# In-projections of three mixers as three products of split rows and weights

### What does this kernel compute?

```python
for l in range(DEPTH):                                   # DEPTH = 2
    x = x + 0.5 * swiglu(rms_norm(x, ffn_norm[l, 0]), ...)
    p = rms_norm(x, mix_norm[l]) @ w_in[l]               # 1024 x 3280
    pa, pb, pc = split_cols(p, GROUP_SPLITS)             # attention, rwkv, delta rule
    ya = dsa_attention(pa, ...)
    yb, v_first = rwkv7_time_mix(pb, ...)
    yc = gated_deltanet(pc, ...)
    x = x + jnp.concatenate([ya, yb, yc], axis=-1) @ w_out[l]
    x = x + 0.5 * swiglu(rms_norm(x, ffn_norm[l, 1]), ...)
...
fq, fk, fv, ff, gq, gk, gv, gg, ga = jnp.split(h @ w_in, offsets, axis=-1)   # 1024 x 3096
```

### Which lines change?

Split products, prepared by ScalarE and GpSimd.

Twelve slots of each mixer's in-projection are multiplied as split products; the first slot (low-rank and small columns) stays in float32. ScalarE writes the rounded slot into spare room in two halves, and GpSimd overwrites the raw slot in the ring with the rest. The normed rows go to `mixed` and the arena, ScalarE rounds them into the place of `xn`, and VectorE overwrites the rows with their rests. In the layers the delta rule's four slots now come before attention's five, which get banks 5 to 7, and TURNS is a new list. In the second mixer the rounded weights lie over `xT`, which is stored to DRAM and loaded back.

```diff
+IN_ORDER = (0, 1, 2, 3, 9, 10, 11, 12, 4, 5, 6, 7, 8)
-RWKV_ROOM = 11268
+RWKV_ROOM = 11272
 TURNS = (
-    "p3 r p2 r2 p r p r p r2 p r7 p r3 p r p r p r6 p r2 p r6 p r p r p r s p r p r8 d r8 s r2 s r4 s "
+    "p3 r p r p2 r p r2 p r4 p r5 p r d r2 d p r p r d r4 p3 r d2 r p r2 p d2 r p r d r p r2 p r p r "
...
+                    e.wait_ge(*dve.at("res", (DEPTH - 1, 1), 1, norm_order["mix2"][-1]))
+                    e.dma_start(x_aside, xT).then_inc(x_saved, 16)
...
+        def three(high, k, low):
+            whole, rest = (w.rearrange("p (k n) -> p k n", k=KC) for w in (high, ring_r[:, k % RING, :]))
+            return lambda c: ((whole[:, c], x_hi[:, c, :]), (whole[:, c], low[c]), (rest[:, c], x_hi[:, c, :]))
+
+        def by_channel_split(e, parts, order, c0, out):
+            for i, c in enumerate(order):
+                for m, (w, x) in enumerate(parts(c)):
+                    made = e.matmul(out, w[:, c0:c0 + P], x, start=i == 0 and m == 0, stop=i == KC - 1 and m == 2)
+            return made
+
+        def by_token_split(e, parts, order, n, out, tile):
+            for i, c in enumerate(order):
+                for m, (w, x) in enumerate(parts(c)):
+                    made = e.matmul(out, x[:, tile * P:(tile + 1) * P], w[:, 0:n], start=i == 0 and m == 0,
+                                    stop=i == KC - 1 and m == 2)
+            return made
...
+        SPLIT_SLOTS = [(1 + n, P_RKV + 2 * n) for n in range(3)] + [(4 + n, P_QKVZ + 2 * n) for n in range(4)] + [
+            (8 + n, P_ATT + 2 * n) for n in range(5)]
...
+            for n, first in SPLIT_SLOTS:
+                k = at + n
+                parts = three(high_of(N, n), k, N.low)
+                for half in range(2):
+                    i = first + half
+                    out = out_of(i)
+                    if first < P_ATT or half == 0:
+                        e.wait_ge(*pool.at("in_low", k, half if first < P_ATT else 1))
+                    if n == 1 and half == 0:
+                        e.wait_ge(*dve.at("rows_low", l))
+                    if first < P_ATT:
+                        made = by_channel_split(e, parts, order, half * P, out[:, :])
+                    else:
+                        for t in range(2):
+                            made = by_token_split(e, parts, order, 256, out[:, 256 * t:256 * t + 256], 2 * half + t)
+                    made.then_inc(*pe.step(("in", l, i), *([("slot", k)] if half else [])))
+                    yield
+
+        def split_in_act(e, N, n):
+            k = N.at + n
+            e.wait_ge(*there(k))
+            if n >= 4:
+                e.wait_ge(*pe.at("slot", k - 2))
+            for half in range(2):
+                e.activation(half_slot(high_of(N, n), half), half_slot(ring[:, k % RING, :], half), ACT.Copy).then_inc(
+                    *act.step(("in_high", k, half)))
+
+        def split_in_pool(e, N, n):
+            k = N.at + n
+            for half in range(2):
+                e.wait_ge(*act.at("in_high", k, half))
+                raw = half_slot(ring[:, k % RING, :], half)
+                e.tensor_tensor(half_slot(ring_r[:, k % RING, :], half), raw, half_slot(high_of(N, n), half).bitcast(F32), ALU.subtract).then_inc(
+                    *pool.step(("in_low", k, half)))
+
+        def rows_high_act(e, N):
+            for c in norm_order[N.tag]:
+                e.wait_ge(*dve.at("normed", N.tag, c))
+                e.activation(x_hi[:, c, :], N.rows[c], ACT.Copy).then_inc(*act.step(("rows_high", N.key, c)))
+
+        def rows_low_dve(e, N):
+            for i, c in enumerate(norm_order[N.tag]):
+                e.wait_ge(*act.at("rows_high", N.key, c))
+                e.wait_ge(*pe.at("rows_used", N.key, c))
+                e.tensor_tensor(N.low[c], N.rows[c], x_hi[:, c, :].bitcast(F32), ALU.subtract).then_inc(
+                    *dve.step(*([("rows_low", N.key)] if i == KC - 1 else [])))
...
-        def strands_pool(e, R, D_, S):
+        def strands_pool(e, R, D_, S, N):
+            for n in range(2, 6):
+                split_in_pool(e, N, n)
             identities_pool(e, ("rwkv", R.l), R, 0, [pe.at("up", R.l, 5)])
+            for n in range(6, IN_SLOTS):
+                split_in_pool(e, N, n)
             dsa_pool(e, S, 0, 1)
...
```

More of the change, by code:

```diff
@@ L213, in build, with arena_r @@
             "p (s n) -> p s n", s=2) for m, n in enumerate(("w_hi", "w_lo")))
+        def arena_r(name, at, n):
+            return over(name, arena_at + 4 * at, n)[:, :]
+        ring_r = over("ring_r", ring_at, RING * SLOT)[:, :].rearrange("p (s n) -> p s n", s=RING)
+        x_r = over("x_r", x_at, KC * SEQ)[:, :]
         def C(name, n=None):
@@ L257, in build @@
                 slots(at, n, who)
+            sources[k + FFN_SLOTS:k + 46] = [w1_in[k + FFN_SLOTS + n] for n in IN_ORDER]
         IN_AT[2], OUT_AT[2] = two_at, two_at + 17
@@ L280, in sync_program @@
                 if k == IN_AT[2] + RING:
+                    e.wait_ge(*dve.at("res", (DEPTH - 1, 1), 1, norm_order["mix2"][-1]))
+                    e.dma_start(x_aside, xT).then_inc(x_saved, 16)
                     e.wait_ge(*dve.at("normed", "mix2", norm_order["mix2"][-1]))
                     e.dma_start(mem, mem_in).then_inc(mem_landed, 16)
+                if k == OUT_AT[2]:
+                    e.wait_ge(*pe.at("in2", G_GLA + 3))
+                    e.wait_ge(x_saved, 16 * (DEPTH + 1))
+                    e.dma_start(xT, x_aside).then_inc(x_back, 16)
                 for l in range(DEPTH):
@@ L396, in norm_act, with norm_dve @@
             root_act(e, tag, bank[7])
-        def norm_dve(e, tag, gains):
+        def norm_dve(e, tag, gains, rows=None):
             root_dve(e, tag)
@@ L401, in norm_dve @@
             for c in norm_order[tag]:
-                e.scalar_tensor_tensor(out=xn[:, c, :], in0=xT[:, c, :], scalar=gains[:, c:c + 1], in1=bank[7][:, :],
+                out = xn[:, c, :] if rows is None else rows[c]
+                e.scalar_tensor_tensor(out=out, in0=xT[:, c, :], scalar=gains[:, c:c + 1], in1=bank[7][:, :],
                                        op0=ALU.mult, op1=ALU.mult).then_inc(*dve.step(("normed", tag, c)))
@@ L871, in identities_pool, with rows_room @@
                     *pool.step(*([("identities", tag, part)] if i else [])))
-        P_LORA, P_SMALL, P_RKV, P_ATT, P_QKVZ = 0, 1, 2, 8, 18
-        def projections_pe(e, l):
-            at = IN_AT[l]
+        P_LORA, P_SMALL, P_RKV, P_QKVZ, P_ATT = 0, 1, 2, 8, 16
+        SPLIT_SLOTS = [(1 + n, P_RKV + 2 * n) for n in range(3)] + [(4 + n, P_QKVZ + 2 * n) for n in range(4)] + [
+            (8 + n, P_ATT + 2 * n) for n in range(5)]
+        P_LAST = P_ATT + 9
+        def rows_room(key, tag, at, rows, first, high):
+            N = Room()
+            N.key, N.tag, N.at = key, tag, at
+            N.rows = [mixed[:, c, :] for c in rows[0]] + [arena[:, a:a + SEQ] for a in rows[1]]
+            N.low = [x_lo[:, c, :] for c in rows[0]] + [arena_r(f"rest{key}_{a}", a, SEQ) for a in rows[1]]
+            N.first, N.high = arena_r(f"first{key}", first, SLOT), high
+            return N
@@ new lines, in high_of, with layer_rows, second_rows @@
+        def high_of(N, n):
+            return N.first if n == 1 else N.high[n % 2]
+        def layer_rows(l, S, D_):
+            at = S.turned_at
+            return rows_room(l, ("mix", l), IN_AT[l], (range(4), (at + 2 * SLOT, at + 2 * SLOT + SEQ, S.late_at,
+                             S.late_at + SEQ)), D_.qk_at, [arena_r(f"high{l}_{n}", at + n * SLOT, SLOT) for n in range(2)])
+        def second_rows(G):
+            return rows_room(DEPTH, "mix2", IN_AT[2], (range(4, 8), range(CROSS_AT, ARENA, SEQ)), G.att_at, [
+                x_r[:, n * SLOT:(n + 1) * SLOT] for n in range(2)])
@@ L880, in out_of, with half_slot, projections_pe @@
+        def half_slot(ap, half):
+            return ap.rearrange("p (k h n) -> p k h n", k=KC, h=2)[:, :, half, :]
+        def projections_pe(e, l, N):
+            at, order = IN_AT[l], norm_order["mix", l]
             def out_of(i):
-                if i >= 3:
+                if i >= P_ATT + 3 or P_RKV < i < P_ATT:
                     e.wait_ge(*act.at("in", l, i - 3))
-                return bank[2 + i % 3]
+                elif i == P_RKV:
+                    e.wait_ge(*act.at("in", l, P_SMALL))
+                return bank[5 + (i - P_ATT) % 3] if i >= P_ATT else bank[2 + i % 3]
+            w = columns(at)
@@ L885, in projections_pe @@
             e.wait_ge(*there(at))
-            by_chunk(e, ("mix", l), lambda c, n: (columns(at)[:, c, P:2 * P], xn[:, c, :]), [out_of(0)[:, :]]).then_inc(
-                *pe.step(("in", l, 0)))
-            yield
-            e.wait_ge(*dve.at("normed", ("mix", l), norm_order["mix", l][-1]))
+            for i, c in enumerate(order):
+                e.wait_ge(*dve.at("normed", ("mix", l), c))
+                e.matmul(bank[2][:, :], w[:, c, P:2 * P], N.rows[c], start=i == 0, stop=i == KC - 1)
```

(132 more changed lines are left out.)

21 lines of the change are left out of this document (14 added, 7 removed), and 14 rows, old and new, of the table TURNS.

### What does the profiler show before the change?

One profiled execution on the slowest core, in us unless ns is written; L12 is line 12 of the kernel. 1 busy time (PEld: TensorE's weight loads), 2 busy tenths in 40 slices (PEclk: granted clock), 3 DMA queues, 4 the chain that ended last, 5 costly groups with the idle time before them and its releaser, 6 DMA issues. The chain is left out here.

```text
span 3782.0 us, 41293 instructions
## 1 busy us (share of the span) xinstructions
PE 3604.0 (95%) x17100; PEld 2760.6 (73%) x17100; DVE 1846.3 (49%) x2873; ACT 1320.5 (35%) x1838; POOL 257.3 (7%) x145
## 2 busy tenths in 40 slices
PE   8999999989999999999999999999999998699995
PEld 6888576866888888885768667888656665578884
DVE  4333235865443444342357654434224323389995
ACT  3222235533321232122255323222123323277772
POOL 1000102000000000001020000000000000122222
PEclk9999999996999999999999869999999979799997
DMA  4443210001223222222100002222220111499994
GB/s 172 145 145 106 77 57 12 1 23 45 87 92 108 89 100 89 101 90 77 60 19 1 1 23 101 100 98 93 78 78 23 56 45 45 169 359 408 408 408 149
DMA packets 65691, 410.31 MB, mean 108 GB/s; under 512 B 6880, under 2 KB 11104, under 8 KB 22240
## 3 DMA queue, kind: packets, MB, share of 16 engines
q1 hardware_dynamic: 63200, 399.27, 28.5%
q0 software_dynamic: 2304, 8.39, 0.6%
HBM read 373.03 MB, written 34.60 MB: 108 GB/s over the span
## 5 line engine op out<-in xcount | busy, mean ns | idle before, releaser
L328 DVE TENSOR_TENSOR w_lo<-ring,w_hi 128x2048 fp32r<-128x2048 f32 x146 | 334.6, 2292 | 871.8 <-ACT w_hi L324 871.8
L324 ACT ACTIVATE w_hi<-ring 128x2048 fp32r<-128x2048 f32 x146 | 280.3, 1920 | 999.8 <-PE bank L451 584.6
L451 PE MATMUL bank<-x_hi,w_lo 128*128 128x512 f32 x1344 | 533.5, 397 | 0.0
L451 PE MATMUL bank<-x_hi,w_hi 128*128 128x512 f32 x1344 | 527.3, 392 | 0.0
L451 PE MATMUL bank<-x_lo,w_hi 128*128 128x512 f32 x1344 | 524.2, 390 | 0.0
L680 PE MATMUL bank<-xn,ring 128*128 128x512 f32 x736 | 323.1, 595 | 0.0
L451 PEld LDWEIGHTS bank<-x_lo,w_hi 128*128 128x128 f32 x1344 | 252.3, 188 | 62.2
L451 PEld LDWEIGHTS bank<-x_hi,w_lo 128*128 128x128 f32 x1344 | 252.3, 188 | 57.9
L451 PEld LDWEIGHTS bank<-x_hi,w_hi 128*128 128x128 f32 x1344 | 252.3, 188 | 54.5
L495 PE MATMUL bank<-h_hi,w_hi 128*128 128x512 f32 x704 | 274.0, 389 | 0.0
L495 PE MATMUL bank<-h_hi,w_lo 128*128 128x512 f32 x704 | 274.0, 389 | 0.0
(11 more groups left out here) (505 smaller groups left out, 5740.3 us busy)
## 6 DMA issues: line engine op xcount, KB each, us to landing
ring<-slots SPq DMA_DIRECT2D x238, 1024.0 KB, 4.9
arena<-slots SPq DMA_DIRECT2D x92, 1024.0 KB, 8.5
x_rows<-v_first SPq DMA_DIRECT2D x23, 512.0 KB, 6.8
xn<-x_rows SPq DMA_DIRECT2D x23, 512.0 KB, 7.9
y_rows<-xn SPq DMA_DIRECT2D x23, 512.0 KB, 8.5
x_aside<-xT SPq DMA_DIRECT2D x2, 2048.0 KB, 6.2
xT<-x_aside SPq DMA_DIRECT2D x2, 2048.0 KB, 7.8
xT<-x_t SPq DMA_DIRECT2D x2, 1024.0 KB, 10.3
```

The lines of the kernel that those rows point to most:

```text
L324: e.activation(w_hi[:, k % 2, :], ring[:, k % RING, :], ACT.Copy).then_inc(*act.step(("hi", k)))
L328: e.tensor_tensor(w_lo[:, k % 2, :], ring[:, k % RING, :], w_hi[:, k % 2, :].bitcast(F32), ALU.subtract).then_inc(*dve.step(("slot", k)))
L451: made = e.matmul(bank[b + f][:, :], w.rearrange("p (k n) -> p k n", k=KC)[:, c, f * P:(f + 1) * P], (x_hi, x_lo)[part][:, c, :], start=c ...
```

### How long did it take before?

| what | before |
|---|---|
| median of 3 runs | 3772.81 us (3772.26 to 3789.59) |
| profiled execution: own time, span | 3783.78 us, 3782.0 us |
| TensorE (PE) busy | 3604.0 us, 95% |
| VectorE (DVE) busy | 1846.3 us, 49% |
| ScalarE (ACT) busy | 1320.5 us, 35% |
| GpSimd (POOL) busy | 257.3 us, 7% |
| float32 in-projection by channel, busy in the three mixers | 98.54, 71.01 and 45.16 us |
| float32 in-projection by token, busy in the three mixers | 77.98, 71.25 and 74.32 us |

### Faster or slower?

Run time went down by 1.1%.

| what | before | after |
|---|---|---|
| median | 3778.32 us (4 runs) | 3742.93 us (4 runs, 3741.96 to 3745.36) |
| ratio of after to before | | 0.9889, 95% interval 0.9865 to 0.9914 |
| profiled span | 3782.0 us | 3743.6 us |

The kernel became faster by 1.1% by the ratio of the runs, 42 us of 3778.32; the medians differ by 35.4 us. Either is about half of the 80 us that were forecast, and 3742.93 us lies inside the stated range of 3655 to 3750 us only because that range reached far to its slow side. Busy times of the page after: engine, us, share of the span, instructions.

The account below looks back on a forecast made before the run. The prediction took TensorE to bound the mixers. About 106 us of its work saved, less 26 us for late slots, row splitting and the recurrences' waits, made 80 us: 3692 us forecast, range 3655 to 3750.

Parts of the forecast that it names:

- 80 us that were forecast: Whole kernel: about 106 us of TensorE work saved less 26 us of costs, so about 80 us faster.
- the allowance of 10 us: Recurrences in the mixers: with less projection work to fill gaps, their waits show more, charged at 10 us.
- the saving of TensorE's work: Projections: 352 channel products save 70 us, 448 token products 25 to 47 us; TensorE loses 95 to 117 us.
- The allowance of 0.39 us: Token products: three split products of 256 columns take 0.34 us if half of 512; 0.39 us allowed, against 0.447 us.
- Splitting the rows: After each mixer's norm: splitting the rows costs about 2 us per mixer, 6 us.
- Late slots: 36 weight slots: landing, ScalarE's copy and GpSimd's rest are mostly covered by the other slot; 10 us charged.
- a slowed VectorE: VectorE's split from the ring took 3.33 us, from the arena 2.28, perhaps from GpSimd beside it; with slack, costs little.

### Why was the prediction right in its prices and wrong in its sum?

- **The main cause.** The change was worth 42 us of 3778.32 (ratio 0.9889, 0.9865 to 0.9914), half of the 80 us forecast. In the profiled executions the span fell by 38.4 us and the second mixer, where the order of the work stayed, by 43.2 us (443.7 to 400.5); nothing came from the two layers. In the two layers, split products saved 26.5 and 24.1 us (float32 products put back there, all else as changed, made them 644.5 and 644.3 us instead of 618.0 and 620.2), and the new order, attention's projections last, cost 23.6 and 24.0 us (644.5 and 644.3 us against 620.9 and 620.3 in the old order, both in float32). They cancelled. The medians agree: with the layers put back to the old order and float32 the kernel took 3745.99 us, with float32 in the new order 3795.16 us, 49 us more.
- **Why the order costs.** Attention's heads are rotated and then turned (transposed by TensorE), tile after tile of 128 tokens: a chain of about 13 us per tile through ScalarE, VectorE, GpSimd and TensorE. Before, TensorE ran the delta rule's projections in its gaps. Now attention waits for the last projection, since the projections' rows and rounded weights lie in its rooms, and TensorE waits 26.4 us in three turns of each layer. That is most of the idle time which the order adds: with float32 products on both sides TensorE idled 30.1 and 29.5 us in the layers of the old order, 59.0 and 59.5 us in the new. With a part of the rotation left out of the changed kernel, that wait fell to 16.3 us and the idle time of both layers by 10.6 us. In the kernel before, moving six turns of projections ahead of eight turns of heads in the list, with no work added, made such gaps (11.39 and 6.29 us) and cost 1.44% (ratio 1.0144, 1.0115 to 1.0174): 35.9 and 24.6 us in the layers.
- **The step that failed** is the allowance of 10 us for "with less projection work to fill gaps, the recurrences' waits show more". It took the filler to be merely shorter and gave the reordering no price at all. The reordering removed the filler from where it was needed, and that term was 48 us for two layers (23.6 and 24.0). It was attention's chain that lost its filler, not the recurrences. The kernel has it: ScalarE's squares of the heads, with which the turning begins, waited for `act.at("in", l, P_ATT + 4 + t // 2)`, a projection of attention's own, and now waits for `act.at("in", l, P_LAST)`, the last of all.
- **Right: what TensorE saves.** The forecast put the saving of TensorE's work at 95 to 117 us. By the distances between starts, a channel product (one float32 product of 512 moving columns, now three split ones) fell from 0.884 to 0.70 us and a token product (256 columns) from 0.447 to 0.354. With 352 and 448 of them that is 65 and 42 us, 107 together, and TensorE's busy time fell by 110 us. The allowance of 0.39 us for three split products of 256 columns was too cautious. The Trainium skill, "FP8 and Floating Point Precision", TensorE Precision Notes, says that true float32 takes four passes through the array; the trace is close to that, 0.884 us being 3.8 times the 0.233 us of one split product.
- **Nearly right: preparation.** Splitting the rows was put at 2 us per mixer. In the first layer the first split product starts 18.3 us after the first projection matmul (390.28 to 408.55 us); before, the same point took 16.5 us (390.97 to 407.48), so 1.8 us. Late slots and a slowed VectorE were put at 10 us and "little"; leaving out the weights' rests in the layers shortened them by 7.1 and 6.8 us, 14 us for two by the profiles (the ratio of that run, 0.9881, can't be told from 0.9889). The second mixer's rests were not left out in any run.
- **The sum again** with what was measured: 107 saved, less 48 for the order, 14 for the rests and 5 for the rows, is 40 us; the runs show 42 and the profile 38. That agreement is in part luck. The second mixer's share of the 107 is 35 us, but it gave 43.2, with the granted clock at 0.93 instead of 0.90; in the run with the layers' float32 products the same code took 413.7 us at 0.90, a gain of 30.0.
- **What stays open.** What sets the granted clock from one execution to the next: unchanged code of the first layer took 609.2 and 620.9 us in two profiles with 29.7 and 30.1 us idle, so a difference of 10 us in one layer of one profile means little, and the idle time is the steadier figure. Where only the turns were moved in the kernel before, idle time rose by 18.0 and 18.2 us, and the rest of the price (17.9 and 6.4 us) is busy time at a lower clock, whose cause is not shown. Whether a sooner end of the turning would end the layers sooner is shown in one layer of two only (605.0 us against 618.0 with a part of the rotation left out, but 623.7 against 620.2 in the second). Nor was attention ahead of the delta rule tried with split products, which needs other rooms for the rows.

### What carries over to other kernels?

When a change reorders work on an in-order engine, ask what each moved piece was filling: a gap in another strand's chain is free only while something independent stands beside it in the list. Follow a saving to what ends last: in the new order the time from the last projection to the out-projection was 374 to 376 us whether the projections were split or float32, against 313.9 us in the old order, so what cheaper products took off ahead of it was already spent behind it. Choose filler that does not share the chain's other engines: with attention's turns moved up between rwkv's levels, TensorE's wait only moved (16.4 us at a line of rwkv instead of 26.4 us in the turning), as rwkv's VectorE step then stood behind the rotation.

### What did the runs show of the hardware that was not expected?

VectorE's operations took longer on average while GpSimd made rests from the ring: a two-input operation on 128x512 float32 1042 instead of 694 ns, one with a scalar and two tensors 1330 instead of 752 ns, and one with a single tensor input 970 instead of 480 ns; without the rests the means were 694, 752 and 480 ns. The medians did not move (693, 752 and 480 ns): single operations took up to 1.91, 2.78 and 2.50 us. One of them in the changed kernel, and the two rests (2.53 us each on average) that GpSimd made of one slot at that time:

```profile
442.81 2.78 DVE L749 SCALAR_TENSOR_TENSOR arena<-arena,par 128x512 f32<-128x512 f32 x1
439.85 5.19 POOL L998 TENSOR_TENSOR ring_r<-ring,high 128x1024 fp32r<-128x1024 f32 x2 [7.28 <-ACT high L990]
```

GpSimd's second rest ended at 445.04 us and the operation at 445.59 us. The Trainium skill, "SBUF — State Buffer", section "SBUF: two separate sides", says that VectorE, in some of its modes or with two inputs in SBUF (then only against a GpSimd instruction that reads SBUF), and GpSimd share a pair of ports under an exclusive lock, so that one blocks the other for a whole instruction. The trace agrees: these operations took their usual time or up to 2.03 us more, which is less than one rest of 2.53 us. In which mode the operation with a single tensor input ran no run shows.

The length of whole layers moved by 10 to 20 us with the granted clock of TensorE. The first layer's unchanged code took 609.2 us with TensorE busy 579.5 us at a mean clock of 0.92 in one profile, and 620.9 us with 590.8 us at 0.90 in another; its idle time was the same, 29.7 and 30.1 us. With attention's turns pulled up, the second layer took 640.7 us with TensorE busy 577.9 us at 0.86, where the changed kernel took 620.2 us with 556.2 us at 0.90 for the same matmuls; the first layers of the two agreed (617.1 and 618.0 us).
